# The last gate round of a decoder layer, token tile by token tile

### What is the reference?

```python
gate = jax.nn.sigmoid(rmsnorm(h, g_ple[l]) @ w_pg[l])
h = h + gate * (p[l] @ w_pp[l])
return rmsnorm(h, g_final)      # y = x * rsqrt(mean(x*x) + EPS) * g, per token
```

### Which lines change?

In the last round TensorE still does `pos` 0 to 4 for both tiles; then it does `pos` 5 to 8 for tile 2 and after them `pos` 5 to 8 for tile 3. The ends of tiles 2 and 3 are no longer interleaved: VectorE adds tile 2 before it clamps tile 3, and each tile has its own mean, logarithm, exponential and refinement. The scaled rows are written to contiguous buffers (in the place of the transposed activations, which are read for the last time by `pos` 3 of the last round as far as these buffers go), and the stores read those instead of `h`, whose tiles lie in pieces of 512 bytes. Tile 2 is scaled by ScalarE as one row; tile 3 in halves, one by each of the two engines.

```diff
@@ -262,6 +262,8 @@
         x1 = at("x1", region1, [P, 4, S], F32R)
         x2 = at("x2", region2, [P, 12, S], F32R)
         x3 = at("x3", region0, [P, 16, S], F32R)
+        out_row0 = at("out_row0", region1, [P, D])
+        out_rows = at("out_rows", region2, [P, 3, D])
         gate_e = at("gate_e", region0 + 16 * D, [P, NT, S])
         gate_inv = at("gate_inv", region0 + 20 * D, [P, 2, S])
         pp = at("pp", region0 + 22 * D, [P, NT, S])
@@ -437,11 +439,15 @@
 
         def gate_clamped(q, t):
 
-            return 5 * NT * q + ((1, 2, 7, 12) if q < NT - 1 else (1, 2, 11, 12))[t]
+            return 5 * NT * q + ((1, 2, 7, 12) if q < NT - 1 else (1, 2, 11, 16))[t]
 
         def gate_added(q, t):
 
-            return 5 * NT * q + ((6, 11, 16, 20) if q < NT - 1 else (6, 10, 16, 20))[t]
+            return 5 * NT * q + ((6, 11, 16, 20) if q < NT - 1 else (6, 10, 15, 20))[t]
+
+        def out_row(t):
+
+            return out_rows[:, t - 1, :] if t else out_row0[:, :]
 
         def round_done(q, t):
 
@@ -607,20 +613,19 @@
                     sp.wait_ge(half_lo, gate_hu(r - 1, 4) + 1)
                     load_pp(r)
 
-            def store_out(t, k, n):
-                sp.dma_start(out_tok[:, t, k * P:(k + n) * P].rearrange("q (m f) -> q m f", m=n),
-                             h[:, k:k + n, t * P:(t + 1) * P]).then_inc(out_stored, 16)
+            def store_out(t, at, n):
+                sp.dma_start(out_tok[:, t, at:at + n], out_row(t)[:, at:at + n]).then_inc(out_stored, 16)
 
             sp.wait_ge(tok_scaled, 1)
-            store_out(0, 0, KT)
+            store_out(0, 0, D)
             sp.wait_ge(tok_scaled_act, 1)
-            store_out(1, 0, KT)
+            store_out(1, 0, D)
             sp.wait_ge(tok_scaled_act, 2)
-            store_out(3, 0, KT // 2)
+            store_out(2, 0, D)
             sp.wait_ge(tok_scaled, 2)
-            store_out(2, 0, KT)
-            sp.wait_ge(tok_scaled, 3)
-            store_out(3, KT // 2, KT // 2)
+            store_out(3, D // 2, D // 2)
+            sp.wait_ge(tok_scaled_act, 3)
+            store_out(3, 0, D // 2)
             sp.wait_ge(out_stored, 16 * (NT + 1))
 
 
@@ -1091,7 +1096,10 @@
                 act.wait_ge(gate_step, gate_clamped(q, t))
                 act.activation(gate_e[:, t, :], gate_e[:, t, :], ACT.Exp).then_inc(exp_done, 1)
 
-            def gate_inverse(q, t):
+            def by_row(rows):
+                return rows.rearrange("q (k c) -> q k c", c=P)
+
+            def gate_inverse(q, t, between=None):
                 n = NT * q + t
                 act.wait_ge(exp_done, n + 1)
                 if t >= 2:
@@ -1100,6 +1108,8 @@
                     act.wait_ge(gate_step, gate_added(q - 1, t + 2))
                 act.activation(gate_inv[:, t % 2, :], gate_e[:, t, :], ACT.Ln, bias=ln_scale_col[:, :],
                                scale=2.0 ** -LN_SHIFT).then_inc(inv_act, 1)
+                if between:
+                    between()
                 act.wait_ge(inv_act, 2 * n + 1)
                 act.activation(gate_inv[:, t % 2, :], gate_inv[:, t % 2, :], ACT.Exp, bias=ln_shift_col[:, :], scale=-1.0)\
                     .then_inc(inv_act, 1)
@@ -1172,17 +1182,25 @@
                     if r == LAST and pos == 6:
                         act.wait_ge(tok_step, 7)
                         act.wait_ge(gained, 14)
-                        act.activation(h[:, :, P:2 * P], h[:, :, P:2 * P], ACT.Copy,
+                        act.wait_ge(half_done, gate_hu(LAST, 4))
+                        act.activation(by_row(out_row(1)), h[:, :, P:2 * P], ACT.Copy,
                                        scale=tok[:, 1, 1:2]).then_inc(tok_scaled_act, 1)
-            gates_of(LAST, 2)
-            gates_of(LAST, 3)
-            gates_of(LAST, 4)
-
-            rms_ln_exp([tok[:, i, 2:4] for i in range(3)], tok_step, 10, tok_act, 2)
+            q = NT - 1
+            gate_exp(q, 2)
+            gate_inverse(q, 2)
+            square_out(q, 2)
+            gate_exp(q, 3)
+            gate_inverse(q, 3, lambda: rms_ln_exp([tok[:, i, 2:3] for i in range(3)], tok_step, 10, tok_act, 2))
             act.wait_ge(tok_step, 14)
-            t = NT - 1
-            act.activation(h[:, 0:KT // 2, t * P:(t + 1) * P], h[:, 0:KT // 2, t * P:(t + 1) * P], ACT.Copy,
-                           scale=tok[:, 1, t:t + 1]).then_inc(tok_scaled_act, 1)
+            act.wait_ge(last_gained, 1)
+            act.activation(by_row(out_row(2)), h[:, :, 2 * P:3 * P], ACT.Copy, scale=tok[:, 1, 2:3])\
+                .then_inc(tok_scaled_act, 1)
+            square_out(q, 3)
+            rms_ln_exp([tok[:, i, 3:4] for i in range(3)], tok_step, 17, tok_act, 4)
+            act.wait_ge(tok_step, 21)
+            act.wait_ge(last_gained, 2)
+            act.activation(by_row(out_row(3)[:, 0:D // 2]), h[:, 0:KT // 2, 3 * P:S], ACT.Copy, scale=tok[:, 1, 3:4])\
+                .then_inc(tok_scaled_act, 1)
 
 
         @block.vector
@@ -1807,23 +1828,27 @@
                         v.wait_ge(tok_step, 7)
                     if r == LAST and pos == 6:
                         v.wait_ge(gained, 14)
-                        rows = h[:, :, 0:P]
-                        v.tensor_scalar(rows, rows, tok[:, 1, 0:1], None, ALU.mult).then_inc(tok_scaled, 1)
-            gates_of(LAST, 2)
-            gates_of(LAST, 3)
-
+                        v.wait_ge(half_done, gate_hu(LAST, 4))
+                        v.tensor_scalar(by_row(out_row(0)), h[:, :, 0:P], tok[:, 1, 0:1], None, ALU.mult).then_inc(tok_scaled, 1)
+            q = NT - 1
+            gate_clamp(q, 2)
+            gate_add(q, 2)
+            gate_clamp(q, 3)
+            v.wait_ge(out_squared, 15)
+            row_bufs = [tok[:, i, 2:3] for i in range(3)]
+            row_mean(row_bufs, 2, 1, tok_step, 7)
+            gain_out(q, 2)
+            refine(row_bufs, row_bufs[1], tok_step, 10, tok_act, 4)
+            gate_add(q, 3)
             v.wait_ge(out_squared, 16)
-            tok_bufs = [tok[:, i, 2:4] for i in range(3)]
-            row_mean(tok_bufs, 2, 2, tok_step, 7)
-            gain_out(NT - 1, 2)
-            gain_out(NT - 1, 3)
-            refine(tok_bufs, tok[:, 1, 2:4], tok_step, 10, tok_act, 4)
-            v.wait_ge(tok_step, 14)
+            row_bufs = [tok[:, i, 3:4] for i in range(3)]
+            row_mean(row_bufs, 3, 1, tok_step, 14)
+            gain_out(q, 3)
+            refine(row_bufs, row_bufs[1], tok_step, 17, tok_act, 6)
+            v.wait_ge(tok_step, 21)
             v.wait_ge(last_gained, 2)
-            rows = h[:, :, 2 * P:3 * P]
-            v.tensor_scalar(rows, rows, tok[:, 1, 2:3], None, ALU.mult).then_inc(tok_scaled, 1)
-            rows = h[:, KT // 2:KT, 3 * P:S]
-            v.tensor_scalar(rows, rows, tok[:, 1, 3:4], None, ALU.mult).then_inc(tok_scaled, 1)
+            v.tensor_scalar(by_row(out_row(3)[:, D // 2:D]), h[:, KT // 2:KT, 3 * P:S], tok[:, 1, 3:4], None, ALU.mult)\
+                .then_inc(tok_scaled, 1)
 
 
         @block.tensor
@@ -2166,7 +2191,7 @@
                         turn(l - 5)
 
 
-            def gate_half(r, pos, between=()):
+            def gate_half(r, pos, between=(), tokens=None):
                 s, (q, tiles) = gate_hu(r, pos), ROUNDS[r]
                 whi, wlo = hi_half(s), lo_half(s)
                 pe.wait_ge(half_lo, s + 1)
@@ -2183,7 +2208,7 @@
                         pe.wait_ge(gate_step, gate_clamped(q - 1, tiles[-1]))
                     else:
                         pe.wait_ge(added, GATES)
-                for t in tiles:
+                for t in tiles if tokens is None else tokens:
                     bk = bank[4 * (q % 2 if pos == 4 else (q + 1) % 2) + t][:, :]
                     for k in range(2):
                         rows = slice(t * P, (t + 1) * P)
@@ -2214,7 +2239,11 @@
                     elif r == 0 and pos == 3:
                         pe.wait_ge(p_landed, 16)
                         between = {0: lambda: turn_p(0), 1: lambda: turn_p(1)}
-                    gate_half(r, pos, between)
+                    if r < LAST or pos <= 4:
+                        gate_half(r, pos, between)
+            for t in ROUNDS[LAST][1]:
+                for pos in range(5, GATE_HUS):
+                    gate_half(LAST, pos, (), (t,))
 
 
 # ---- launch: one core; inputs and outputs as the reference has them ----
```

### Where does the old version spend its time?

How to read it: one execution, slowest core, us unless ns; L and a number is a source line. 1 busy time by engine, 2 the same in 40 slices (tenths; PEclk the granted TensorE clock), 3 DMA queues, 4 the chain that set the end, 5 groups by cost and what they waited for, 6 DMA issues and landing times.

```text
span 2544.1 us, 29568 instructions
## 1 busy us (share of the span) xinstructions
PE 2493.0 (98%) x11406; PEld 2060.3 (81%) x11406; DVE 1621.5 (64%) x1922; ACT 1044.9 (41%) x1430; POOL 186.8 (7%) x166
## 2 busy tenths in 40 slices
PE   7999999999998999999999999999999999999996
PEld 6888888888877888888888888888888888888884
DVE  5666666688887423433333333359999999995466
ACT  5444444444444324333333333334333333345344
POOL 5111111112113000000000000000000000000110
PEclk9999999999999999999999999999999999999998
DMA  5232222332332432655566665567545656543323
GB/s 168 67 82 75 73 76 73 83 83 67 83 82 71 144 99 83 214 176 178 181 186 186 186 186 179 180 237 256 190 170 208 248 199 231 190 142 125 106 91 116
DMA packets 388784, 367.03 MB, mean 144 GB/s; under 512 B 5388, under 2 KB 319400, under 8 KB 388040
## 3 DMA queue, kind: packets, MB, share of 16 engines
q1 hardware_dynamic: 388584, 365.57, 45.2%
q10 hardware_dynamic: 96, 0.02, 0.0%
HBM read 302.66 MB, written 62.91 MB: 144 GB/s over the span
## 4 chain that ended last, share of the span: by engine, by line
PE 77%; issue 10%; DVE 7%; ACT 4%; POOL 2%; DMA 0%; DVEq 0%; SPq 0%; POOLq 0%; ACTq 0%
PE bank L1833 24%; PE bank L1835 24%; PE bank L1834 24%; POOL tmp L705 2%; PE bank L1873 1%; DVE w_lo L1198 1%; ACT w_hi L750 1%; ACT y L772 0%; ACT ez L770 0%; DVE zv L1287 0%; DVE b L1261 0%; PE bank L1912 0%; DMA w_raw<-in_w_in 0%; DVE ql L1301 0%; PE bank L2151 0%
## 5 line engine op out<-in xcount | busy, mean ns | idle before, releaser
L1833 PE MATMUL bank<-u_hi,w_hi 128*128 128x512 f32 x1920 | 761.1, 396 | 5.1 <-POOL w_lo L633 1.8
L1835 PE MATMUL bank<-u_hi,w_lo 128*128 128x512 f32 x1920 | 748.8, 390 | 0.0
L1834 PE MATMUL bank<-u_lo,w_hi 128*128 128x512 f32 x1920 | 748.1, 390 | 0.0
L1198 DVE TENSOR_TENSOR w_lo<-w_raw,w_hi 128x2048 fp32r<-128x2048 f32 x132 | 305.9, 2317 | 511.9 <-ACT w_hi L750 511.7
L1833 PEld LDWEIGHTS bank<-u_hi,w_hi 128*128 128x128 f32 x1920 | 361.1, 188 | 83.8 <-issue 7.5
L1834 PEld LDWEIGHTS bank<-u_lo,w_hi 128*128 128x128 f32 x1920 | 361.1, 188 | 76.7 <-issue 3.6
L1835 PEld LDWEIGHTS bank<-u_hi,w_lo 128*128 128x128 f32 x1920 | 360.7, 188 | 76.0
L1833 PE MATMUL bank<-w_hi,forms 128*128 128x512 f32 x896 | 349.4, 390 | 0.5 <-DVE h L1667 0.5
L1835 PE MATMUL bank<-w_hi,forms 128*128 128x512 f32 x896 | 348.7, 389 | 0.0
L1834 PE MATMUL bank<-w_lo,forms 128*128 128x512 f32 x896 | 348.6, 389 | 0.0
L750 ACT ACTIVATE w_hi<-w_raw 128x2048 fp32r<-128x2048 f32 x137 | 261.1, 1906 | 176.9 <-PE bank L1835 165.5
(11 more groups left out here) (244 smaller groups left out, 2952.0 us busy)
## 6 DMA issues: line engine op xcount, KB each, us to landing
w_raw<-in_w_up SPq DMA_DIRECT2D x64, 1024.0 KB, 6.4
w_raw<-in_w_in SPq DMA_DIRECT2D x57, 1024.0 KB, 5.6
forms_scratch<-stage SPq DMA_DIRECT2D x32, 1792.0 KB, 7.3
forms<-forms_scratch SPq DMA_DIRECT2D x56, 1024.0 KB, 7.5
ring<-in_w_down SPq DMA_DIRECT2D x40, 1024.0 KB, 5.2
w_raw<-in_w_down SPq DMA_DIRECT2D x24, 1024.0 KB, 5.1
ring<-in_w_pg SPq DMA_DIRECT2D x20, 1024.0 KB, 5.1
w_raw<-in_w_out SPq DMA_DIRECT2D x16, 1024.0 KB, 5.1
```

The lines of the kernel that those rows point to most:

```text
L1198: v.tensor_tensor(w_lo[:, unit.slot, :], w_raw[:, unit.slot, :], w_hi[:, unit.slot, :].bitcast(F32), ALU.subtract).then_inc(w_lo_ready, 1)
L1833: pe.matmul(ps, whi, xhi, start=start, stop=False, skip_group_check=shared)
L1834: pe.matmul(ps, whi, xlo, start=False, stop=False, skip_group_check=shared)
L1835: return pe.matmul(ps, wlo, xhi, start=False, stop=stop, skip_group_check=shared)
```

### How fast was the old version?

| what | before |
|---|---|
| median of the runs | 2544.36 us |
| the profiled execution's own time | 2545.92 us |
| its span | 2544.1 us |
| TensorE busy | 2493.0 us (98%) |
| VectorE busy | 1621.5 us (64%) |
| ScalarE busy | 1044.9 us (41%) |

### What happened to the run time?

Run time stayed within half a per cent, down by 0.17%.

The changed kernel takes 2539.69 us (median of 20 runs, 2537.97 to 2541.73), the kernel before 2544.22 us over 20 runs (2542.79 to 2546.30). The ratio is 0.9983, interval 0.9977 to 0.9989: about 4.5 us less.

The account below looks back on a forecast made before the run. It took the last 30 us as bound by TensorE, then a serial tail of VectorE, ScalarE and stores. Computing ends unchanged near 2535.6, the last megabyte lands near 2540.5, the end is 2541.0 us, range 2538.5 to 2543.3.

Parts of the forecast that it names:

- TensorE stands about 2 us: Last round's matmuls: TensorE waits for late lo halves of the last two units; tile 2 ends near 2519.6, tile 3 near 2525.1.
- The computing ends where it did: Compute tail: last scaling near 2535.6 against 2535.66 before, so no gain; the stall pays for the shorter chain.
- chain of 10.1 us: Tile 3's path from VectorE finishing adding tile 2, about 2525.4, to the last scaling near 2535.6.
- 13.8 less 2.8, 0.6 and 1.3, plus 0.45 and 0.4: Old first-clamp-to-last-scaling time, less tile 2's adding steps, one gain and row scaling, plus tile 2's logarithm and exponential, longer ScalarE half row.
- The stores: After the last scaling: 1 MB left instead of 2 MB taking 8 us; whole rows 5.1 us, short pieces 5.6 to 6.
- 3.3 us less: Whole kernel: last megabyte lands near 2540.5 and, with the tail after it, the end comes about 3.3 us sooner, near 2541.
- The way to a slower kernel: Stall drops TensorE to half clock, some ten matmuls 0.2 us longer each, contiguous rows no faster: 2545, slower by 0.6 us.

### Why was the prediction right in its direction and near in its size?

**The main cause.** The change gains its time behind the last computation, in the stores. Before, 2.1 MB left at some 289 GB/s after the last scaling of a row, and that took 8.44 us to the end of the span. After, tile 2's rows, 1 MB, have left while tile 3 is computed, the last 1 MB goes in pieces of 4 KB at some 400 GB/s, and 3.97 us are left. That is 4.47 of the 4.64 us by which the end came nearer, counted in both traces from the first matmul of the last `p @ w_pp`. Two runs show both parts. With everything changed but the rows stored from `h` in pieces of 512 bytes, the last scaling stayed where it was and 5.15 us were left; with contiguous rows as the only change to the kernel before, 6.01 us. Alone they save 3.29 and 2.43 us, together 4.47 and not 5.72: faster stores are worth less when fewer bytes are left for them.

The parts can also be put on one after the other. Contiguous rows move the end from 34.84 to 32.40 us. Separate ends of the two tiles move it only to 32.10: the stores win 2.06 us, and the last scaling comes 1.76 later, as tile 3 now waits for all of tile 2's steps. TensorE's order by tile then moves it to 30.20, and without that order the separate ends would have been worth 0.3 us. The order by tile with the two ends still together was not run.

**TensorE stands about 2 us, and tile 2 is complete sooner, tile 3 later: right.** Reckoned from when the lo parts of the last two weight halves were ready, the forecast had tile 2 complete 2.3 us sooner and tile 3 1.9 later. The trace shows waits of 0.33 and 1.50 us (the forecast had only the longer one), tile 2's clamp 1.93 us sooner and the last matmul's end 2.16 later. With the scalings of tiles 0 and 1 moved behind these weight splits the long wait went, and the kernel took 2537.90 us instead of 2539.69.

**The computing ends where it did: right.** The forecast was a chain of 10.1 us from VectorE's last step on tile 2 to the last scaling, ending as before; its terms (13.8 less 2.8, 0.6 and 1.3, plus 0.45 and 0.4) add up to 9.95. Tile 3's clamp starts at 16.43 us and the last scaling ends at 26.23, 9.8 us later and 0.17 sooner than before. That the chain hangs on tile 2 and not on the last matmul was the forecast's ground, and the run with TensorE's old order bears it out: the last matmul ended 2.14 us sooner and the end came 1.90 us later.

**The stores: right in kind, the gain too small.** This is the term that was mis-sized. The forecast took 5.1 us from issue to landing for the last megabyte, the figure of a 1 MB weight load, and its 3.3 us less leave some 5.2 us from the last scaling to the end; it was 3.97. (Its own terms give a little more: 2535.6 and 5.1 make 2540.7, not 2540.5, and about 0.4 us lie behind the last landing in both traces.) The last megabyte is two stores of 512 KB, issued 0.4 us apart, that landed 2.6 and 3.5 us after their issues. The 1 MB store of tile 2, issued alone, took 3.9 us.

The rate was not what the forecast had wrong: the weight loads before reached 410 GB/s too. At that rate 1 MB takes an estimated 2.6 us, so about 2.5 us of a load's 5.1 were not the moving of its bytes, and about 1.3 of the store's 3.9. What makes this part longer for the loads was not tested. The forecast also gave whole rows only 0.5 to 0.9 us over short pieces (5.1 against 5.6 to 6); they were worth 1.18 (3.97 us left against 5.15).

So the forecast gave 3.3 us and the profiles show 4.64 (medians 4.53), and its 2541.0 stands 1.3 us above the measured 2539.69.

The Trainium skill, page "DMA: Bandwidth & Descriptors", section "Anatomy of one DMA — SWDGE (gpsimd) path", gives 2.0 us plus the bytes at 436 GB/s for one DMA as a fit to DMAs issued by GpSimd, which is an estimated 4.4 us for 1 MB. The store of tile 2, issued by SyncE, took 3.9, which is 0.5 less; one store does not show which of the two terms is smaller.

**The way to a slower kernel did not come.** The forecast feared that the stall drops TensorE to half clock and that whole rows move no faster. The granted clock was 1.00 over the whole stretch with the stall (2507.3 to 2523.4), and the contiguous rows moved at about 400 GB/s instead of 289.

### What carries over to other kernels?

When a kernel ends in stores, read the time from the last computing instruction to the end of the span, and ask how many bytes are left at that point and in what pieces: finishing one part early pays even if the last part is computed no sooner. An order that completes one tile early needs its last operands early too; look at what stands in the engines' programs between the weight splits, since side work put there was worth 1.6 us here. A last matmul that came 2 us later cost nothing here, as the engine that takes its result was busy with the tile before.

### What did the runs show of the hardware?

**The size of the pieces.** Pieces of 512 bytes moved at about 289 GB/s with the DMA engines busy throughout (4144 packets for 2.1 MB). The same 2.1 MB in pieces of 4 and 8 KB, with contiguous rows as the only change to the kernel before, moved at 411 GB/s on average over the eleven full slices (433 packets). The Trainium skill, page "DMA: Bandwidth & Descriptors", section "Specifications", names 512 bytes as the least transfer for full rate. The traces do not agree for these stores: at 512 bytes they had about 70% of what whole rows reached, and the measurement decides.

**The issue of a store.** The answer of the trace for the stores' line, before and then after: times of the issuing instruction in ns, least, median and largest.

```profile
L611 SPq DMA_DIRECT2D out<-h x5: 387/632/3008, 2515.1 to 2536.0; - x5
```

```profile
L617 SPq DMA_DIRECT2D out<-out_rows x4: 332/372/431, 2513.5 to 2533.6; - x4
```

With short pieces and two other stores still under way, one issue occupied SyncE for 3.0 us; in the changed kernel none took over 0.43. With contiguous rows as the only change to the kernel before, the last store was issued behind two others as well, and took 0.79. Here nothing waited behind the long issue, since it was the last store; that loads behind it on the same queue would be held up is not shown by a run. What makes it long was not tested.

**The clock.** Both kernels have the same idle time of TensorE near 2487 us (1.88 before, 1.87 after). In the profiled execution of before the clock was then 0.78 on average for 7.6 us, in that of after it stayed at 1.00. One execution's trace is not enough to call such a drop a property of the kernel; it is worth 1.66 us here (26 matmuls in 7.61 us against 5.95), more than several of the differences read above, which is why they are counted from a matmul behind it.
